# Normalizing the next unit's input inside the up projection, and interleaving the out projection with its norm

### Which function is being tuned?

```python
h = rms_norm(x, attn_norm_w)
q_d, k_d, v_d, q_s, k_s, v_s = split(h @ w_in)          # 3072 columns
o_d = diff_attn(q_d, k_d, v_d)                          # 4 heads, chunk-causal, relative bias
o_s = stick_breaking(q_s, k_s, v_s)                     # 8 heads, strictly causal
x = x + concat(norm(o_d), norm(o_s)) @ w_out
u = rms_norm(x, ffn_norm_w) @ w_up                      # 2 * 2816 columns
c = conv_b + sum(padded_u[i:i+s] * conv_w[i] for i in range(3))
gate, val = split(c)
x = x + (silu(gate) * val) @ w_down
y = rms_norm(x, final_norm_w)
```

### What was edited?

It does three things. The four x tiles of the next unit are loaded one at a time into a new tile `xs_stage`, normalized and transposed into `mixT`, after the pieces 1, 3, 5 and 7 of the up projection; the projections read `mixT`, and the `xt` tiles are still loaded at the start of the unit, for the residual. The out projection goes tile by tile over both halves of its weights, and the norm and transposes of a tile come after the matmuls of the tile behind it. The squares of the norms are written to `hb` instead of a slot of the shared arena. The units are collected in a list first, so that each knows the next.

```diff
+            xs_stage = sb("xs_stage", [128, D], F32)
...
-            def norm_transpose(t, tok0, nt, hbi):
-                xres = "xt%d" % t
-                col = 2 * t
-                rms_rstd(xt[t], nt, xres, col)
+            def norm_transpose(xtile, xres, tok0, nt, hbi, col, dstT, dres):
                 hbt = hb[hbi]
                 hres = "hb%d" % hbi
+                rms_rstd(xtile, nt, xres, col, hbt, hres)
...
+            def phase1_tile(U, ti):
+                tok0, nt = U.tiles[ti]
+                SC.dma(lambda e: e.dma_start(out=xs_stage[0:nt, :], in_=U.x_src(tok0, nt)), "xs_stage", writes=["xs_stage"])
+                norm_transpose(xs_stage, "xs_stage", tok0, nt, ti % 2, 2 * ti, mixT, "mixT")
...
-            def run_unit(U):
+            def run_unit(U, nextU):
...
-                for ti, (tok0, nt) in enumerate(tiles):
-                    norm_transpose(ti, tok0, nt, ti % 2)
+                hsrc = mixT
...
-                for half in range(2):
-                    w = wget(6 + half)
-                    for ti, (tok0, nt) in enumerate(tiles):
-                        bank = 2 + (ti % 2)
+                wA = wget(6)
+                wB = wget(7)
+                prev = None
+                for ti, (tok0, nt) in enumerate(tiles):
+                    for half in range(2):
+                        w = wA if half == 0 else wB
+                        bank = 2 + half
...
-                    wdone()
-                for ti, (tok0, nt) in enumerate(tiles):
-                    norm_transpose(ti, tok0, nt, ti % 2)
+                    if prev is not None:
+                        norm_transpose(xt[prev[0]], "xt%d" % prev[0], prev[1], prev[2], prev[0] % 2, 2 * prev[0], hT, "hT")
+                    prev = (ti, tok0, nt)
+                norm_transpose(xt[prev[0]], "xt%d" % prev[0], prev[1], prev[2], prev[0] % 2, 2 * prev[0], hT, "hT")
+                wdone()
+                wdone()
...
                     wdone()
+                    if nextU is not None and k in (1, 3, 5, 7) and (k // 2) < len(nextU.tiles):
+                        phase1_tile(nextU, k // 2)
```

More of the change, by code:

```diff
@@ L458, in build_program, with rms_rstd @@
             evac_rr = [0]
[L460 to L465, removed]
+            def rms_rstd(xtile, nt, xres, col, junk, jres):
+                SC.op("act", lambda e: e.activation(out=junk[0:nt, 0:512], in_=xtile[0:nt, 0:512], func=AF.Square,
+                                                    accum_out=stat[0:nt, col:col + 1]), reads=[xres], writes=[jres, "stat%d" % col])
+                SC.op("act", lambda e: e.activation(out=junk[0:nt, 512:1024], in_=xtile[0:nt, 512:1024], func=AF.Square,
+                                                    accum_out=stat[0:nt, col + 1:col + 2]), reads=[xres], writes=[jres, "stat%d" % (col + 1)])
                 SC.op("dve", lambda e: e.tensor_tensor(out=stat[0:nt, col:col + 1], in0=stat[0:nt, col:col + 1],
@@ L472, in rms_rstd @@
                       reads=["stat%d" % col], writes=["stat%d" % col])
-            def norm_transpose(t, tok0, nt, hbi):
-                xres = "xt%d" % t
-                col = 2 * t
-                rms_rstd(xt[t], nt, xres, col)
+            def norm_transpose(xtile, xres, tok0, nt, hbi, col, dstT, dres):
                 hbt = hb[hbi]
                 hres = "hb%d" % hbi
-                SC.op("dve", lambda e: e.tensor_scalar_mul(out=hbt[0:nt, :], in0=xt[t][0:nt, :], scalar1=stat[0:nt, col:col + 1]), reads=[xres, "stat%d" % col], writes=[hres])
+                rms_rstd(xtile, nt, xres, col, hbt, hres)
+                SC.op("dve", lambda e: e.tensor_scalar_mul(out=hbt[0:nt, :], in0=xtile[0:nt, :], scalar1=stat[0:nt, col:col + 1]), reads=[xres, "stat%d" % col], writes=[hres])
                 pT = PS[7][:].bitcast(BF16).rearrange("p (a b) -> p a b", a=8)
@@ L485, in norm_transpose @@
                           reads=[hres, "cstb"], writes=["ps7"])
-                SC.op("dve", lambda e: e.tensor_copy(out=hT[:, :, tok0:tok0 + nt], in_=pT[:, :, 0:nt]), reads=["ps7"], writes=["hT"])
+                SC.op("dve", lambda e: e.tensor_copy(out=dstT[:, :, tok0:tok0 + nt], in_=pT[:, :, 0:nt]), reads=["ps7"], writes=[dres])
+            def phase1_tile(U, ti):
+                tok0, nt = U.tiles[ti]
+                SC.dma(lambda e: e.dma_start(out=xs_stage[0:nt, :], in_=U.x_src(tok0, nt)), "xs_stage", writes=["xs_stage"])
+                norm_transpose(xs_stage, "xs_stage", tok0, nt, ti % 2, 2 * ti, mixT, "mixT")
             class Unit:
                 pass
-            def run_unit(U):
+            def run_unit(U, nextU):
                 T = U.T
@@ L506, in feat_major @@
                             SC.op("pe", lambda e, c=c, gi=gi, bank=bank: e.matmul(
-                                PS[bank][:, 0:T], lhsT=wb[w][:, c, gi * 128:(gi + 1) * 128], rhs=hT[:, c, 0:T],
-                                start=(c == 0), stop=(c == 7)), reads=["wb%d" % w, "hT"], writes=[PSn[bank]])
+                                PS[bank][:, 0:T], lhsT=wb[w][:, c, gi * 128:(gi + 1) * 128], rhs=hsrc[:, c, 0:T],
+                                start=(c == 0), stop=(c == 7)), reads=["wb%d" % w, "mixT"], writes=[PSn[bank]])
                         for di, (dst, dres, p0, p1) in enumerate(dst_list[gi]):
@@ L524, in tok_major @@
                             SC.op("pe", lambda e, c=c, bank=bank, tok0=tok0, nt=nt: e.matmul(
-                                PS[bank][0:nt, 0:512], lhsT=hT[:, c, tok0:tok0 + nt], rhs=wb[w][:, c, :],
-                                start=(c == 0), stop=(c == 7)), reads=["wb%d" % w, "hT"], writes=[PSn[bank]])
+                                PS[bank][0:nt, 0:512], lhsT=hsrc[:, c, tok0:tok0 + nt], rhs=wb[w][:, c, :],
+                                start=(c == 0), stop=(c == 7)), reads=["wb%d" % w, "mixT"], writes=[PSn[bank]])
                         sg = stg[bank]
@@ L842, in run_unit @@
                     col = 8 + 2 * ti
-                    rms_rstd(xt[ti], nt, "xt%d" % ti, col)
+                    rms_rstd(xt[ti], nt, "xt%d" % ti, col, hb[ti % 2], "hb%d" % (ti % 2))
                     SC.op("dve", lambda e, ti=ti, nt=nt, col=col: e.scalar_tensor_tensor(
@@ L872, in prompt_near @@
                 return near
+            units = []
             for b in range(NSEQ):
-                if b > 0:
-                    SC.op("pool", lambda e: e.memset(halo[:], 0.0), reads=["halo"], writes=["halo"])
                 for G in range(NU):
@@ L915, in build_program @@
                     U.sb_blocks = sb_blocks
[L916 to L955, removed]
@@ L956, in build_program, with sample_pre @@
-            for i in range(2):
-                SC.dma(lambda e, i=i: e.dma_start(out=halo[:, i, :], in_=dap(sconv, i * 2 * DFF, [[1, 128], [128, 44]]),
-                                                 allow_slow_non_contiguous=True), "prm", reads=["halo"], writes=["halo"])
+                    units.append((U, "p", b, G))
+            def sample_pre():
+                SC.op("pool", lambda e: e.memset(halo[:], 0.0), reads=["halo"], writes=["halo"])
+                cache_jobs = []
+                for h in range(4):
+                    cache_jobs.append(("k", [(cdk[h], 0, 128)], kT[h], "kT%d" % h))
+                for p in range(4):
+                    cache_jobs.append(("k", [(csk[2 * p], 0, 64), (csk[2 * p + 1], 64, 64)], kT[4 + p], "kT%d" % (4 + p)))
+                for h in range(4):
+                    cache_jobs.append(("v", [(cdv[h], 0, 128)], (Vd, h * 128, 128), "Vd"))
+                for hh in range(8):
+                    cache_jobs.append(("v", [(csv[hh], 0, 64)], (Vs, hh * 64, 64), "Vs"))
+                for ji, (kind, srcs, dst, dres) in enumerate(cache_jobs):
+                    sl = ji % 2
+                    cst_f = ar_f32(sl * 8, 2048).rearrange("p (a b) -> p a b", a=16)
+                    cres = arr(sl * 8, 8)
+                    wd_tot = sum(s[2] for s in srcs)
+                    for (src, coff, wd) in srcs:
+                        SC.dma(lambda e, src=src, coff=coff, wd=wd, cst_f=cst_f: e.dma_start(
+                            out=cst_f[:, :, coff:coff + wd], in_=src.rearrange("(a p) d -> p a d", p=128)), "cst%d" % sl, writes=cres)
+                    if kind == "v":
+                        vt, vo, vw = dst
+                        SC.op("pool" if ji % 2 else "dve", lambda e, vt=vt, vo=vo, vw=vw, cst_f=cst_f: e.tensor_copy(
+                            out=vt[:, 0:16, vo:vo + vw], in_=cst_f[:, :, 0:vw]), reads=cres, writes=[dres])
+                    else:
+                        bres = arr(16, 4)
+                        cbf = ar_bf(16, 2048).rearrange("p (a b) -> p a b", a=16)
+                        SC.op("dve", lambda e, cbf=cbf, cst_f=cst_f: e.tensor_copy(out=cbf[:, :, :], in_=cst_f[:, :, :]), reads=cres, writes=bres)
+                        for half in range(2):
+                            pT = PS[half][:].bitcast(BF16).rearrange("p (a b) -> p a b", a=8)
```

(29 more changed lines are left out.)

### Where does the old version spend its time?

How to read it: one execution, slowest core, us unless ns; L and a number is a source line. 1 busy time by engine, 2 the same in 40 slices (tenths; PEclk the granted TensorE clock), 3 DMA queues, 4 the chain that set the end, 5 groups by cost and what they waited for, 6 DMA issues and landing times.

```text
span 10478.2 us, 94679 instructions; the slowest of 8 cores (10390.5 to 10478.2 us)
## 1 busy us (share of the span) xinstructions
PE 6641.5 (63%) x30413; PEld 2990.8 (29%) x30413; DVE 3258.9 (31%) x4675; ACT 4729.8 (45%) x9481; POOL 2583.1 (25%) x4041
## 2 busy tenths in 40 slices
PE   0000676777777676776776676777776767777745
PEld 0000333232423232332423232423322333324223
DVE  0000323333233323233233333232333333332332
ACT  0000335364573435373663445464743353645724
POOL 1000222232152213131241213141421222321412
PEclk9999677777787678788888788888886888888875
DMA  3223130301203130302103121203021303021052
GB/s 76 78 66 104 57 112 14 109 15 69 65 9 109 49 101 29 105 1 97 37 31 102 53 81 57 77 33 101 1 74 64 112 25 109 16 80 54 17 133 90
DMA packets 221473, 683.01 MB, mean 65 GB/s; under 512 B 88050, under 2 KB 112298, under 8 KB 163374
## 3 DMA queue, kind: packets, MB, share of 16 engines
q1 hardware_dynamic: 191118, 576.08, 16.8%
q0 software_dynamic: 29856, 100.88, 2.9%
HBM read 549.57 MB, written 127.31 MB: 65 GB/s over the span
## 4 chain that ended last, share of the span: by engine, by line
PE 34%; ACT 19%; DVE 17%; DMA 13%; issue 8%; POOL 8%; SPq 0%; ACTq 0%; DVEq 0%; POOLq 0%
PE psa L830 7%; ACT AR L686 5%; ACT AR L688 5%; PE psa L506 5%; DVE AR L808 4%; DVE AR L633 4%; DVE AR L805 4%; POOL gT L814 4%; PE psa L787 3%; ACT AR L714 3%; ACT AR L800 3%; PE psa L761 3%; PE psa L607 2%; PE psa L612 2%; PE psa L524 2%
## 5 line engine op out<-in xcount | busy, mean ns | idle before, releaser
L787 PE MATMUL psa<-hT,wb 128*128 128x512 bf16 (+1 forms) x5984 | 1492.8, 410 | 502.1 <-ACT AR L800 482.7
L712 POOL TENSOR_TENSOR AR<-AR 128x512 bf16<-128x512 bf16 (+4 forms) x1280 | 1235.9, 966 | 1065.9 <-PE psa L708 444.4
L716 DVE TENSOR_TENSOR AR<-AR 128x512 bf16<-128x512 f32 (+4 forms) x1416 | 809.0, 571 | 1565.4 <-ACT AR L714 686.6
L483 PE MATMUL psa<-cstb,hb 128*128 128x128 bf16 (+1 forms) x1040 | 127.6, 299 | 1540.1 <-DVE hb L480 1540.1
L787 PEld LDWEIGHTS psa<-hT,wb 128*128 128x128 bf16 x5984 | 587.7, 106 | 1403.0 <-ACT AR L800 639.0
L805 DVE SCALAR_TENSOR_TENSOR AR<-AR,cw 128x512 f32<-128x512 f32 (+1 forms) x748 | 537.4, 718 | 1072.6 <-ACT AR L800 1072.6
L596 ACT ACTIVATE AR<-psa,cbias 128x512 bf16<-128x512 f32 (+1 forms) x1220 | 740.5, 641 | 251.7 <-PE psa L586 152.8
L798 ACT ACTIVATE AR<-psa 128x512 f32<-128x512 f32 (+1 forms) x748 | 429.3, 574 | 908.5 <-POOL AR L796 670.6
L830 PE MATMUL psa<-wb,gT 128*128 128x512 bf16 (+1 forms) x2860 | 710.1, 417 | 200.6 <-POOL gT L814 189.3
L723 PE MATMUL psa<-AR,Vs 128*64 128x512 bf16 (+4 forms) x1416 | 553.1, 391 | 436.0 <-DVE AR L716 429.9
L688 ACT ACTIVATE AR<-AR 128x512 bf16<-128x512 f32 (+4 forms) x1416 | 753.2, 532 | 124.5 <-ACT AR L686 3.0
(11 more groups left out here) (137 smaller groups left out, 8703.1 us busy)
## 6 DMA issues: line engine op xcount, KB each, us to landing
wb<-wsc SPq DMA_DIRECT2D x425, 1024.0 KB, 5.0
xt<-xp SPq DMA_DIRECT2D x64, 512.0 KB, 6.4
yp<-xt POOLq DMA_DIRECT2D x64, 512.0 KB, 4.4
wsc<-wb SPq DMA_DIRECT2D x25, 1024.0 KB, 4.5
pdk<-stg POOLq DMA_DIRECT2D x64, 256.0 KB, 3.1
pdv<-stg POOLq DMA_DIRECT2D x64, 256.0 KB, 3.8
psk<-stg POOLq DMA_DIRECT2D x64, 256.0 KB, 3.8
psv<-stg POOLq DMA_DIRECT2D x64, 256.0 KB, 3.7
```

Source lines behind the costliest of these rows:

```text
L712: SC.op("pool", lambda e: e.tensor_tensor(out=Lsum[0:ksz, c0:T], in0=Lsum[0:ksz, c0:T], in1=Lp[0:ksz, c0:T], op=ALU.add), reads=arr(20, 1) ...
L716: SC.op("dve", lambda e: e.tensor_tensor(out=Wt[0:ksz, c0:T], in0=Et[0:ksz, c0:T], in1=Xt[0:ksz, c0:T], op=ALU.mult), reads=arr(eb, 2) + a ...
L787: SC.op("pe", lambda e, c=c, bank=bank, gv=gv: e.matmul(PS[bank][:, 0:T], lhsT=wb[w][:, c, gv * 256 + s_ * 128: gv * 256 + (s_ + 1) * 128] ...
```

### How long did it take before?

| | us |
|---|---|
| time, median of 2 runs | 10481.77 (10474.94 to 10488.59) |
| profiled execution, its own time | 10479.29 |
| its span, slowest core (core 5) | 10478.2 |
| spans of the other cores | 10390.5 to 10467.1 |
| PE busy | 6641.5 (63%) |
| ACT busy | 4729.8 (45%) |
| DVE busy | 3258.9 (31%) |
| POOL busy | 2583.1 (25%) |

### What was predicted before the run?

The prediction took a serial ring through ScalarE, VectorE and GpSimd to bound the up projection. It summed 10482 - 413 - 96 + 476 = 10449 us, with some 10 back at the sample unit: 10440 us, range 10310 to 10580 us.

### Faster or slower?

New time over old: 1.0159, so slower.

The changed kernel is slower: ratio to the kernel before 1.0159, 95% interval [1.0109, 1.0209]. The fastest executions are 10525.4 us against 10370.1 us, 155 us apart; the medians 10630.8 us of 11 against 10382.5 us of 10; the profiled executions have spans of 10613.4 and 10478.2 us, 135 us apart. The forecast was no change, 10440 us with a range of 10310 to 10580 us. It counted from 10482 us; from there the ratio gives 10649 us. (The time of one kernel differs from one execution to the next with the granted clock, by some 120 us among the executions that the ratio compares, so stages are compared by what the change touches, over all eight cores.)

The account below looks back on a forecast made before the run.

Parts of the forecast that it names:

- The up projection is a ring, and a tile put into it costs 7.8 us, 476 us in all: Up projection: a serial ring through ScalarE, VectorE and GpSimd; each prefetched tile adds 7.8 us, 61 tiles 476 us.
- Interleaving the out projection with its norms saves 6 us a unit, 96 us: From out projection to up projection: 29.0 us becomes 23, about 6 us x 16 = 96 us less.
- interleaving hides three of four norms behind out-projection matmuls: Out projection: three of four norms hidden behind matmuls; a tail of some 5.5 us and the transposes stay.
- Each of 15 unit ends gives 27.5 us, 413 us: Unit boundaries: the third projection group starts near 6583, not 6610.6; about 27.5 us less at 15 boundaries, 413 us.
- The sample unit gives 10 us: The sample unit's boundary: gives some 10 us more back, taking 10449 to 10440 us.
- x is not late: Prefetch in the up projection: the load of x is hidden, as TensorE ends a group about 10 us before its SiLU.
- The one way to slower that the forecast named: Up projection: x, issued behind a weight load, lands after the SiLU; each tile costs 12 us, the time is 10700 us.

### Why was the prediction wrong?

The main cause of the measured slowdown is the place of the prefetched tiles' transposes in TensorE's program. Each of the 61 prefetched tiles costs the up projection 7.6 us (2582 against 2119 us over the 16 prompt units, mean of the cores), 463 us in all, and the shorter unit ends give back only 335 of it. With the same loads and norms in the same places, but the transposes and their copy two gate products later, the price fell to 1.0 us a tile, the up projection to 2182 us, and the kernel became faster than the one before (ratio 0.974 [0.9601, 0.9878]).

- *The up projection is a ring, and a tile put into it costs 7.8 us, 476 us in all.* Right: 7.6 us and 463 us. The mechanism was right too; from the start of the last SiLU to the end of the next product, where the forecast added up 16.4 us, the traced unit has 16.1. The transposes wait for a norm that itself stands behind the last SiLU; meanwhile TensorE does nothing for 13.67 us, so ScalarE then waits 5.38 and 0.95 us for matmuls. The restart is slow: 16 matmuls take 5.65 us there and 3.63 us in the ring without a prefetched tile, and the granted clock over the whole up projection of one unit fell from 0.89 to 0.79. The first matmuls behind the stop start 0.427 us apart at a granted clock of 0.50; 512 columns in 0.427 us is the level of 1.2 GHz.
- *Interleaving the out projection with its norms saves 6 us a unit, 96 us.* Wrong, and the largest miss: the stage went from 474 to 477 us over 16 units. The step that failed is "interleaving hides three of four norms behind out-projection matmuls". It followed the order of TensorE and left out that VectorE has an order as well: the statistics add of a tile stands behind the next tile's residual adds, which wait for that tile's last matmul. In the units traced TensorE's four waits for the norms stayed at 2.20 to 2.27 us each. In the kernel before, with only the interleaving, the time did not move (ratio 1.0011 [0.9939, 1.0084]); with the norm's operations ahead of the next tile's adds as well the stage went to 421 us, so the order was the larger part of the miss, and the saving is still 3.3 us a unit and not 6.
- *Each of 15 unit ends gives 27.5 us, 413 us.* The mechanism held: the first two groups of projections run at once, and the third waits for an evacuation that stands behind the final norms (10.0 us after the down matmuls, as forecast). The size was off: 335 us, 78 less. The 31.5 us from the last down matmul's end to the first projection were read from one unit; over the 15 unit ends of all cores the mean is 28.5, which makes 45 us of the miss. And the projections, which now have a stop of 6.5 us behind their second group, take 5.7 us longer a unit and not 4: the 13 matmuls behind the stop take 4.25 us, 0.33 each, against 0.23 before the stop.
- *The sample unit gives 10 us.* It gave 4: its preceding stop fell by 53 us and its own stages grew by 49.
- *x is not late.* Right: in the traced unit the load of a tile was issued at 6499.23, 9 us before the squares at 6508.20, and those started in the SiLU's wake with no wait for it.

The sum read -413 - 96 + 476 - 10, that is -43 us; the runs showed -335 + 3 + 463 - 4, about +127. The 99 us of the out projection and the 78 us of the unit ends make the difference between no change and slower. The one way to slower that the forecast named was a dearer tile, with x late; what failed was the gains, for which it named no doubt.

The load of the Ln and Exp table took 1.28 us in the unit traced, and Ln started as it ended. On table loads the Trainium skill, "ScalarE: Activation LUTs", section "What ACT_TABLE_LOAD costs", gives about 1283 ns for a load and about 1380 ns more for a drain, 2.66 us for a switch. The trace agrees with the first number (1.28 us) and not with the second: the load at 6509.68 ends at 6510.96, and Ln starts at 6510.97. An estimate from that page of the Trainium skill would put a tile's two switches at 5.3 us, where the trace has 2.6. On the clock the Trainium skill, "TensorE: Matmul & The Clock Gate", section "What's actually happening", knows two levels, 1.2 and 2.4 GHz, by how busy the engine has been; in the unit traced the trace agrees, with matmul starts 0.427 us apart at a granted clock of 0.50 after the stop of 13.67 us, and 1.00 from 6486.9 to 6504.0 and from 6517.7 on. Elsewhere the granted clock of the same core also stands at 0.81, for about 1360 us in the changed kernel and 1460 in the one before, a level that the section does not have.

### What carries over to other kernels?

An operation put into a stage is priced by its place in every engine's program, not by its length: a small dependent operation at the head of an engine that runs ahead spends that engine's lead (here 1.0 us of transposes cost 6.6 us a tile), and the cure is to issue it later, once its input is ready. When two stages are interleaved, write down the order on each engine in turn; here a 0.15 us add behind another tile's evacuation kept the norms from being hidden, and only with the norms' operations put ahead did the stage get shorter, by 53 us where interleaving alone gave nothing. And gains at a boundary are to be averaged over all boundaries before they are weighed against a cost.

### What did the runs show of the hardware?

The switch between the SiLU table and the Ln and Exp table cost 1.28 us each way and nothing beside it: with the transposes issued later the loads run from 6201.30 to 6202.58 and from 6205.52 to 6206.80, the instructions before them end at 6201.29 and 6205.51, and those behind them start at 6202.60 and 6206.82. Both loads with the squares, Ln and Exp, 4.5 us of work, added only 1.0 us to a ring period of 5.8 us, since ScalarE had waits of 2.29 and 0.41 us in it and gave up 0.7 us of the next one. TensorE's stop before the transposes is paid twice, by the wait and by the restart: TensorE stood from 6498.67 to 6512.34, the granted clock was 0.50 from 6504.0 to 6517.7, and the 16 matmuls behind the stop took 5.65 us against 3.63.
